# An encoder layer on eight cores: block 0's layer norm on VectorE two gaps later, four V slots throughout, and masked V tiles in buffers of their own

## The edit

Block 0's norm is applied on VectorE for all four row tiles (before for the last two), and each `ap1` comes two gaps later, with cast and transpose two gaps behind it (before, five for the first two tiles). V has four slots for all 192 blocks. The masked copy of a V tile is written to `vmt[j]`, which lies over `A2` and `Y2`, one product behind the store of the plain tile instead of five behind the eviction; the columns of ones in `vst` need no second setting, and the next eviction into `vst[j]` waits for the masking, not for the masked store. The load of block 0's `A2` and `Y2` waits for the masked stores. The fourth and seventh x1 buffers are swapped.

```diff
--- before.py
+++ after.py
@@ -24,7 +24,7 @@
 NB = NOWN // 512
 NX1, NX2 = 7, 3
 RATE, HOLD = 1.43, 30
-ON_DVE = ((0, 2), (0, 3))
+ON_DVE = ((0, 0), (0, 1), (0, 2), (0, 3))
 
 NKV = 18
 XSEQ = [(0, n) for n in range(2, 10)] + [(1, n) for n in (2, 3, 4, 5, 6, 7, 10, 11, 8, 9)] + [(0, n) for n in range(4, 10)]
@@ -35,15 +35,10 @@
 UNITS = [(c, h, hp) for c in range(2) for h in range(2) for hp in range(4)]
 NG = len(UNITS) * 24
 NBK = NG // 2
-NVX, VEND = NV + 2, 144
 
 
 def sl(start, n, step=1):
     return slice(start, start + (n - 1) * step + 1, step)
-
-
-def v_slot(bi):
-    return bi % NVX if bi < VEND else (bi - VEND) % NV
 
 
 def tally(keys):
@@ -107,7 +102,7 @@
             elif kind == "v":
                 self.defer(1, "stv", p)
                 if (c, n) in SHARED:
-                    self.defer(5, "vm", p)
+                    self.defer(1, "vm", p)
             elif kind == "u":
                 self.defer(1, "conv", i, j)
             elif kind == "gb":
@@ -271,7 +266,7 @@
         if 1 <= g <= NG:
             self.tl.append(("mul", g - 1))
         if g % 2 == 0 and g < NG:
-            while self.nv <= g // 2 + (NVX if self.nv < VEND else NV) - 2 and self.ready(self.nv // 12):
+            while self.nv <= g // 2 + 2 and self.ready(self.nv // 12):
                 self.tl.append(("vl", self.nv))
                 self.nv += 1
         if g == NG - 20:
@@ -294,7 +289,7 @@
             if self.nkq == 0 and self.avail and self.hold <= 16:
                 self.tl.append(("kq", 0))
                 self.nkq = 1
-            if self.nv < NVX - 1 and self.avail and self.hold <= 12:
+            if self.nv < 3 and self.avail and self.hold <= 12:
                 self.tl.append(("vl", self.nv))
                 self.nv += 1
         elif self.g >= NG + 4:
@@ -376,14 +371,7 @@
         for p in self.v_use:
             old = [q for q in self.v_use if prods[q][3] == prods[p][3] and self.v_use[q] == self.v_use[p] - 1 and q in self.vm]
             if old:
-                self.vm_before[p] = self.vm_use[old[0]]
-        self.vr = tally(p for p in evacs if p in self.vm_before)
-        self.v_prev, self.v_nuse, last = {}, {}, {}
-        for bi in range(NBK):
-            old = last.get(v_slot(bi))
-            self.v_prev[bi] = old
-            self.v_nuse[bi] = 1 if old is None else self.v_nuse[old] + 1
-            last[v_slot(bi)] = bi
+                self.vm_before[p] = self.vm[old[0]]
         self.cv = tally((t[1], t[2]) for t in tl if t[0] == "conv")
         self.ctile = {i: k for k, i in enumerate(t[1] for t in tl if t[0] == "hbg")}
         self.ctiles = list(self.ctile)
@@ -483,9 +471,9 @@
                 n = 2 * tt + half
                 self.take("mix", 0, tt, half, pair=(n + 1) % 3)
                 self.lead += [(2 * n + 1, ("mix", 0, tt, half)), (2 * n + 2, ("mxe", 0, tt, half))]
-            at = 4 * tt + 6
+            at = 4 * tt + 8
             self.lead.append((at, ("ap1", 0, tt)))
-            self.lead += [(at + (2 if (0, tt) in ON_DVE else 5), (op, 0, tt)) for op in ("cast", "tr")]
+            self.lead += [(at + 2, (op, 0, tt)) for op in ("cast", "tr")]
         self.lead += [(5, ("xl2", 0, 3)), (18, ("al", 1))] + [(2 * k - 4, ("wdl", k)) for k in range(6, 11)]
         self.lead.sort(key=lambda it: it[0])
         for tb in range(NB):
@@ -632,7 +620,6 @@
     ones = place(end1, "ones", [128, 2], BF16)
     mhalf = place(end1, "mhalf", [128, 8], F32)
     rs = ring(end1, "rs", 2, [8], F32)
-    xe = place(end1, "xe", [128, 8, 4], BF16)
     stats = ring(end1, "stats", 2, [2, 6], F32)
     mv = ring(end1, "mv", 2, [2], F32)
     sc = ring(end1, "sc", 2, [2], F32)
@@ -688,7 +675,9 @@
     spans["Kp1"] = (spans["a_Kp"][0] + 8192, spans["a_Kp"][1])
     row = lambda name: (name, [128, D], F32)
     wq_t, = over(("a_Qp", "a_Qp"), ("wq", [128, 2, 2048], BF16))
-    Vt += [over((name, name), ("Vx" + name, [128, 8, 192], BF16))[0][:] for name in ("a_Y2", "a_A2")]
+    vm_t, = over(("a_Y2", "a_Y2"), ("vm", [128, 2, 768], BF16))
+    vm_u, xe = over(("a_A2", "a_A2"), ("vmu", [128, 2, 768], BF16), ("xe", [128, 8, 4], BF16))
+    vmt = [t[:, i] for t in (vm_t, vm_u) for i in range(2)]
     fw0, fw1 = over(("Kp0", "Kp0"), ("fw0", [128, 4, 512], F32))[0], over(("Kp1", "Kp1"), ("fw1", [128, 4, 512], F32))[0]
     fx0, fx1 = over(("a_hb", "a_hb"), ("fx0", [128, 4, 513], F32), ("fx1", [128, 4, 513], F32))
     x2a, x2b = over(("xT0", "xT0"), row("x2a"), row("x2b"))
@@ -708,7 +697,7 @@
     x1h, = over(("a_At", "a_At"), row("x1h"))
     x1T, hT_hi = over(("a_PT", "a_PT"), ("x1T", [128, 8, 512], BF16), ("hThi", [128, 2, 512], BF16))
     x2 = [t[:] for t in (x2a, x2b, x2c)]
-    x1 = [t[:] for t in (x1a, x1c, x1d, x1h, x1e, x1f, x1g)]
+    x1 = [t[:] for t in (x1a, x1c, x1d, x1g, x1e, x1f, x1h)]
     x1b = lambda tb, tt: (x1bt if tb else x1bt0)[:, (4 * tb + tt) % 3]
     wr23, sg, ob = ([t[:, i] for i in range(2)] for t in (wr_t, sg_t, ob_t))
     hT = lambda f: hT_lo[:, f, :] if f < 20 else hT_hi[:, f - 20, :]
@@ -728,7 +717,7 @@
     vb_n = {}
     for bi in range(NG // 2):
         if attn_block(bi)[2] > 0:
-            vb_n[bi] = len([x for x in vb_n if v_slot(x) == v_slot(bi)]) + 1
+            vb_n[bi] = len([x for x in vb_n if x % NV == bi % NV]) + 1
     st_no = tally(P2.st_list)
     n_ym = len(P1.gb_use)
 
@@ -752,8 +741,8 @@
     s_wd = [sem("wd%d" % i) for i in range(NF // 2)]
     s_q = [sem("Q%d" % i) for i in range(2)]
     s_k = [sem("K%d" % i) for i in range(2)]
-    s_v = [sem("V%d" % i) for i in range(NVX)]
-    s_vb = [sem("Vb%d" % i) for i in range(NVX)]
+    s_v = [sem("V%d" % i) for i in range(NV)]
+    s_vb = [sem("Vb%d" % i) for i in range(NV)]
     s_ats = sem("stored_At")
     s_a2, s_y2 = sem("A2"), sem("Y2")
     s_x2 = [sem("x2_%d" % i) for i in range(NX2)]
@@ -764,7 +753,6 @@
     s_evA, s_evD = sem("evac_by_act"), sem("evac_by_dve")
     s_ved = sem("v_ones_set")
     s_vm = sem("v_masked")
-    s_vr = sem("v_ones_again")
     s_hbg = sem("h_edges_copied")
     s_cv = sem("conv_op_done")
     s_ym = sem("y_op_done")
@@ -963,9 +951,9 @@
                     g = t[1]
                     bi = g // 2
                     ui, blk, di, m = attn_block(bi)
-                    vsl, pt = v_slot(bi), PT[g % NPT]
+                    vsl, pt = bi % NV, PT[g % NPT]
                     w.wait_ge(s_mul, g + 1)
-                    w.wait_ge(s_v[vsl], 16 * P1.v_nuse[bi])
+                    w.wait_ge(s_v[vsl], 16 * (bi // NV + 1))
                     if di > 0:
                         w.wait_ge(s_vb[vsl], 16 * vb_n[bi])
                     if bi == 0:
@@ -1064,7 +1052,7 @@
                         if P1.v_use[p]:
                             w.wait_ge(s_vst[j], 16 * P1.v_use[p])
                         if p in P1.vm_before:
-                            w.wait_ge(s_vms[j], 16 * P1.vm_before[p])
+                            w.wait_ge(s_vm, P1.vm_before[p])
                         e.activation(out=vst[j][:].rearrange("p (a g w) -> p a g w", g=3, w=64)[:, :, 0:3:2, :], in_=bank(b).rearrange("p (a g w) -> p a g w", g=2, w=64), func=AF.Copy).then_inc(s_evA, 1)
                     else:
                         s, use = P1.st_slot[p]
@@ -1188,7 +1176,7 @@
                     if tb:
                         w.wait_ge(s_a1n, k - 1)
                     elif tt == 3:
-                        w.wait_ge(s_ats, 16 * len(UNITS))
+                        w.wait_ge(s_S, NG)
                     w.wait_ge(s_mmx, 2 * kk - 1)
                     e.scalar_tensor_tensor(out=zb[:, hsl], in0=pp[u][:, 0, :], scalar=rs[tb % 2][:, 2 * tt:2 * tt + 1], in1=x2[xs][:, hsl], op0=ALU.mult, op1=ALU.add).then_inc(s_mxd, 1)
                     w.wait_ge(s_mmx, 2 * kk)
@@ -1303,9 +1291,6 @@
                             e.tensor_scalar(out=v_ones(j), in0=v_ones(j), scalar1=vld[:, 0:1], scalar2=None, op0=ALU.mult).then_inc(s_ved, 1)
                         else:
                             e.memset(v_ones(j), 1.0).then_inc(s_ved, 1)
-                    if p in P1.vm_before:
-                        w.wait_ge(s_vms[j], 16 * P1.vm_before[p])
-                        e.memset(v_ones(j), 1.0).then_inc(s_vr, 1)
                     if P1.ev_eng[p] != "D":
                         continue
                     w.wait_ge(s_prod, p + 1)
@@ -1343,8 +1328,9 @@
                     w.wait_ge(s_const["vld"], 16)
                     w.wait_ge(s_init, 5)
                     w.wait_ge(*ev_sem(p))
-                    w.wait_ge(s_vst[j], 16 * (P1.v_use[p] + 1))
-                    e.tensor_scalar(out=vst[j][:], in0=vst[j][:], scalar1=vld[:, 0:1], scalar2=None, op0=ALU.mult).then_inc(s_vm, 1)
+                    if P1.vm_use[p] > 1:
+                        w.wait_ge(s_vms[j], 16 * (P1.vm_use[p] - 1))
+                    e.tensor_scalar(out=vmt[j][:], in0=vst[j][:], scalar1=vld[:, 0:1], scalar2=None, op0=ALU.mult).then_inc(s_vm, 1)
                 elif t[0] == "mul":
                     g = t[1]
```

(13 more changed lines are left out.)

## What the kernel has to compute

```python
def _layer(x, w_in, conv_w, g_attn, g_conv, w_o, ln1_g, ln1_b, w_gate, w_up, w_down, ln2_g, ln2_b):
    p = x @ w_in                       # 1024 -> q | k | v | u | gate_b | gate_c, 512 columns each
    attn = _mixed_dilated_attention(q, k, v)      # 8 heads of 64, (window, dilation) = (128,1), (512,4), (2048,16)
    conv = gate_b * conv3(gate_c * u)             # depthwise, centred
    mix = concat([_rmsnorm(attn, g_attn), _rmsnorm(conv, g_conv)]) @ w_o
    x = _layernorm(ALPHA * x + mix, ln1_g, ln1_b)
    ffn = (silu(x @ w_gate) * (x @ w_up)) @ w_down      # D_FF = 2816
    return _layernorm(ALPHA * x + ffn, ln2_g, ln2_b)
```

## Where the time went without the edit

| | |
|---|---|
| median of 3 runs (lowest to highest) | 3631.34 us (3192.65 to 3730.85) |
| time of the profiled execution | 3201.41 us |
| its span, slowest of 8 cores | 3199.9 us (3167.7 to 3199.9) |
| mean granted clock, by core | 0.991 to 0.995 |
| TensorE matmul busy | 3089.5 us (97%) |
| VectorE, ScalarE, GpSimd busy | 1550.3, 965.0, 1146.8 us |
| TensorE's share of the chain that ended last | 85% |
| DMA in that chain | 5% |
| TensorE busy from 1148 us on | 2042.1 of 2052 us |
| median time to landing of a V load, of a V store | 5.9 us, 6.4 us |

### Its profile

The page is one execution under the profiler, slowest core; times in us unless marked ns, Lnnn a source line. Parts: engine busy times, 40 slices in busy tenths (PEclk is TensorE's granted clock), DMA queues, the critical chain, the costliest instruction groups (busy, mean ns, idle before and its releaser), DMA issues.

```text
span 3199.9 us, 53607 instructions; the slowest of 8 cores (3167.7 to 3199.9 us)
## 1 busy us (share of the span) xinstructions
PE 3089.5 (97%) x18624; PEld 1499.0 (47%) x18624; DVE 1550.3 (48%) x2322; ACT 965.0 (30%) x1277; POOL 1146.8 (36%) x789
## 2 busy tenths in 40 slices
PE   7989899998998989999999999999999999999998
PEld 3435555554555434444444444444444444444443
DVE  2226678575777744334343443343434443434333
ACT  1117677775777511111111111111111111111110
POOL 1302233040365644343442543424424334244230
PEclk9999999999999999999999999999999999999999
DMA  9798788779689564543434435434353354343531
GB/s 191 128 211 210 168 193 177 191 169 214 151 199 213 163 172 119 184 145 109 168 122 152 142 99 178 145 109 167 118 163 135 106 172 144 116 161 112 171 109 70
DMA packets 364181, 493.27 MB, mean 154 GB/s; under 512 B 174224, under 2 KB 288912, under 8 KB 361488
## 3 DMA queue, kind: packets, MB, share of 16 engines
q1 hardware_dynamic: 228224, 355.81, 35.6%
q0 software_dynamic: 53088, 81.33, 13.8%
q10 hardware_dynamic: 82608, 52.71, 6.9%
HBM read 433.19 MB, written 99.61 MB: 167 GB/s over the span
## 4 chain that ended last, share of the span: by engine, by line
PE 85%; DMA 5%; SPq 2%; issue 2%; ACT 2%; DVE 2%; POOL 1%; ACTq 0%; DVEq 0%; POOLq 0%
PE ps L888 38%; PE ps L900 19%; PE ps L932 12%; PE ps L874 6%; PE ps L990 4%; PE ps L928 3%; PE ps L960 3%; DMA vs<-a_vst 2%; DMA a_win<-w_in 1%; DMA a_st<-w_o 1%; ACT a_PT L1105 1%; DMA a_Vt<-vs 1%; SPq L1599 0%; SPq L1651 0%; SPq L1648 0%
## 5 line engine op out<-in xcount | busy, mean ns | idle before, releaser
L932 PE MATMUL ps<-a_xT,a_win 128*128 128x512 bf16 x2624 | 615.2, 384 | 62.1 <-DVE a_hb L1316 20.6
L888 PE MATMUL ps<-c_x1T,a_win 128*128 128x512 bf16 x2816 | 625.5, 379 | 0.0
L888 PE MATMUL ps<-c_x1T,c_wr 128*128 128x512 bf16 x2784 | 619.0, 379 | 0.0
L1036 ACT ACTIVATE c_sg<-ps 128x512 f32<-128x512 f32 x352 | 210.4, 598 | 1255.5 <-PE ps L888 1255.5
L1232 DVE TENSOR_TENSOR c_hTlo<-ps,c_sg 128x512 bf16<-128x512 f32 x320 | 221.1, 691 | 736.0 <-PE ps L888 731.9
L888 PEld LDWEIGHTS ps<-c_x1T,a_win 128*128 128x128 bf16 x2816 | 274.9, 98 | 330.4
L1105 ACT ACTIVATE a_PT<-ps 128x1024 bf16<-128x1024 f32 x384 | 388.2, 1024 | 122.6 <-PE ps L960 115.1
L888 PEld LDWEIGHTS ps<-c_x1T,c_wr 128*128 128x128 bf16 x2784 | 271.8, 98 | 326.9
L932 PEld LDWEIGHTS ps<-a_xT,a_win 128*128 128x128 bf16 x2624 | 251.9, 98 | 350.7 <-issue 85.4
L1438 POOL TENSOR_TENSOR sc<-sc,mhalf 128x1 f32<-128x1 f32 x128 | 78.7, 615 | 838.9 <-DVE sc L1147 838.3
L1355 DVE TENSOR_TENSOR a_PT<-a_PT,a_et 128x1024 bf16<-128x1024 bf16 x384 | 316.1, 836 | 129.8 <-ACT a_PT L1105 127.5
(11 more groups left out here) (140 smaller groups left out, 2935.2 us busy)
## 6 DMA issues: line engine op xcount, KB each, us to landing
a_win<-wgu SPq DMA_DIRECT2D x176, 512.0 KB, 3.8
c_wr<-wgu SPq DMA_DIRECT2D x174, 512.0 KB, 3.8
a_Vt<-vs SPq DMA_DIRECT2D x196, 192.0 KB, 5.9
yo<-c_ob POOLq DMA_DIRECT2D x63, 512.0 KB, 3.3
a_xT<-xt POOLq DMA_DIRECT2D x23, 1026.0 KB, 16.6
vs<-a_vst SPq DMA_DIRECT2D x88, 192.0 KB, 6.4
a_Kp<-ks ACTq DMA_DIRECT2D x16, 1024.0 KB, 11.1
wgu<-w_gu POOLq DMA_DIRECT2D x22, 512.0 KB, 21.2
```

The lines of the kernel that those rows point to most:

```text
L888: mm = e.matmul(pp[u][:, g, :], lhsT=wr[wr_slot(gi)][:, g, k, :], rhs=x1T[:, k, :], start=k == 0, stop=k == 7, skip_group_check=True)
L932: mm = e.matmul(bank(b)[:, 0:4 if i < 0 else 512], lhsT=win[:, cb, k, j * 128:(j + 1) * 128], rhs=rhs, start=k == 0, stop=k == 7, skip_gro ...
L1036: e.activation(out=sg[f % 2][:], in_=pp[u][:, 0, :], func=AF.Silu).then_inc(s_sg, 1)
```

## Forecast, written ahead of the run

TensorE was taken as the bound, with room almost only in the first 1150 us. 9 + 8 - 4 = 13 us off 3201.4 us, or about 3180 from the lowest time; between them 3184 us, range 3166 to 3207.

## On the chip

The kernel needs nearly the same time, 0.3% more.

The change made the kernel slower by 0.3%: the ratio to the kernel before is 1.003, 95% interval [1.002, 1.004], about 9.6 us of 3196.55 (0.003 x 3196.55). The median of 22 runs is 3206.12 us against 3196.55 us of 22 runs of before; some executions of both have one die at a lower clock, and the ratio leaves these out. The forecast was 3184 us. The profiled execution of the change took 3213.92 us, near the upper end of such runs.

A forecast was written before the change was run, and what follows sets the result against it.

The forecast's parts named there:

- the masked tiles: At 205 to 240 and 335 to 372 us: masked V copies in own buffers win 9 of TensorE's 16.6 us idle.
- the norm of block 0: Switch to the second phase: VectorE's 5.5 us wait for GpSimd ends, saving 8 of TensorE's 17.3 us for the h product.
- the slots: V loads up to block 144: they start two blocks later, charged at 4 us more.
- still about four blocks in which to land: V loads with four slots: each still has about four blocks to land, so only 4 us are charged.
- two gaps of TensorE: TensorE idle 16.6 us in all, at 205 to 240 and 335 to 372 us; 9 us counted on.
- The other way out: Late V loads open gaps all through the attention: 5 us per 100 over 650 us, about 3216 us; no own chance given.

## Afterwards

### Why the prediction was wrong

The main cause of the measured 0.3% is the V slots. Four slots in place of six, alone in the old kernel, gave a ratio of 1.0029 [1.0016, 1.0042], the change gave 1.003, and with six slots given back from block 36 on, all else as changed, it was 0.9999 [0.9987, 1.001].

The forecast was a sum: 9 us less by the masked tiles, 8 us less by the norm of block 0, 4 us more by the slots, 13 us less in all. Measured were about 9.6 us more. The slots alone cost 0.29%, some 9 us, and set the sign; neither of the two gains showed in the time. So all three terms were mis-sized, by about 5, 9 and 8 us. That 3206.12 us still lies below the forecast's upper end of 3207 us is owed to the width of the range, not to the argument.

**The cost of the slots (forecast 4 us): the step that failed.** It went by the row of a stretch with four slots, 910 to 1000 us, where TensorE idled 10.4 us, and by "still about four blocks in which to land". The four blocks were right and too few. On the slowest core the 192 blocks take 864 us (235.8 to 1099.6 us), 4.5 us each. A load may start when the block four before its own is done, and from its issue to the moment TensorE wants it there are 15.4 us in the median, 15.5 us for the load issued at 333.80 us. With six slots it is two blocks more, 23.5 us in the median of the kernel before. The median V load lands after 5.1 us (6.2 before), but those in flight beside a burst (1 MB of x, one or two weight casts, often 1 MB of K) took up to 24.3 us on this core, and up to 26.3 us on core 1. Such loads are late with 15.4 us at hand and mostly in time with 23.5: TensorE waited 1.0 us for V loads with six slots and 26.6 us with four, in the mean of the cores, though in the kernel before, too, loads took up to 27.3 us (core 4). I should have asked for the longest landing, not the median. And 910 to 1000 us was the wrong yardstick: in the profiled runs hardly any wait at 820 to 1000 us is for a V load (0.5 us before, 0.3 after). The price sits in 205 to 400 and 540 to 820 us, 25.6 of the 26.6 us.

That the other traffic on the DMA engines is needed for this price is shown by leaving out the 22 copies that cast w_gate and w_up in HBM, which changes no V load: the wait for V loads fell from 26.6 to 6.5 us, and the two kernels came within 0.5 us (3172.4 us in three executions of the old one and 3172.9 in two of the changed one). A second part is the order of issue on SyncE's queue: behind stores that wait, a V load can go out after its slot is free. In the trace of the change the last load to land before each of the 57 waits of the eight cores was issued within 1 us of that in 36 cases, and up to 6.3 us late in the others; summed up, this lateness is about a third of the waiting, and it can account for no more. The Trainium skill says in "DMA: Bandwidth & Descriptors", Queues, rings and completion order, that each DMA engine takes turns, packet by packet, between the queue rows that have work for it. The trace fits that, though it does not show the order of packets: the V load issued at 333.80 us on SyncE's queue took 23.6 us while GpSimd's queue carried x and a cast and ScalarE's carried K.

**The masked tiles (forecast 9 us less).** Masked V tiles in buffers of their own were to end two gaps of TensorE. The mechanism was right: the masking no longer waits 8.57 us for a store, and the waits for stores at 205 to 400 us fell from 13.7 to 3.6 us. The size was not. With four slots, buffers of their own moved the ratio from 1.0029 to 1.004, inside the intervals: no gain in the time. The mean of the eight spans was 8.2 us above the kernel before with four slots alone and 5.8 us above it with the masks' buffers as well, a gain of 2.4 us that the slowest core does not have. In the stretches of the two gaps, 205 to 240 and 335 to 372 us, the DMA engines show a busy share of 1.01, and much of what the stores gave back at 205 to 400 us came again as waits for V loads, 0 before and 8.8 us after. Part of the relief of the stores wasn't the masks' at all: four slots alone, with masking in place, brought the waits for stores from 22.8 to 9.6 us.

**The norm (forecast 8 us less).** VectorE's wait for GpSimd's small product in the norm was to go, and TensorE's wait for the h product (gate_c times u on VectorE) to halve with it. The first came true: 5.5 us before, 0.8 us after. The second did not. The norm alone brought the wait for the h product from 17.9 to 15.8 us, 1.3 us of that came back as waits for evictions of gate_c and gate_b, and the time went from 3199.0 to 3198.8 us (two executions). VectorE's own order of work sets the switch, with GpSimd's conv passes in it. The timeline of the changed kernel just ahead of its longest wait at the switch:

```profile
1143.91 3.24 DVE L1206 SCALAR_TENSOR_TENSOR c_x1g<-c_x1g,mv,c_lnp 128x1024 f32<-128x1024 f32 x1 [0.82 <-POOL sc L1424]
1144.53 1.53 POOL L1487 TENSOR_TENSOR a_yst<-a_gbp,a_ct 128x512 bf16<-128x512 f32 x1
1146.04 1.68 POOL L1471 TENSOR_SCALAR a_ct<-a_hb,cwt 128x512 f32<-128x512 f32 x1
1147.26 1.53 DVE L1208 SCALAR_TENSOR_TENSOR c_x1g<-c_x1g,sc,c_lnp 128x1024 f32<-128x1024 f32 x1
1147.71 1.64 POOL L1474 TENSOR_SCALAR a_t<-a_hb,cwt 128x512 f32<-128x512 f32 x1
...
1149.49 1.26 POOL L1476 TENSOR_TENSOR a_ct<-a_ct,a_t 128x512 f32<-128x512 f32 x1
...
1150.86 0.75 DVE L1324 SCALAR_TENSOR_TENSOR a_ct<-a_hb,cwt,a_ct 128x512 f32<-128x512 f32 x1 [2.07 <-POOL a_ct L1476]
...
1151.53 0.68 DVE L1301 TENSOR_TENSOR a_hb<-ps,a_gcs 128x512 f32<-128x512 f32 x1
...
1152.36 1.87 PE L920 MATMUL ps<-a_xT,a_win 128*128 128x512 bf16 x4 [6.88 <-DVE a_hb L1301]
```

The h product (L1301) that frees TensorE's bank stands behind the two passes of the last row tile (L1206, L1208), and then behind GpSimd's conv passes (L1471, L1474, L1476), whose result VectorE takes up ahead of it (L1324). That moving rows of the norm to VectorE cannot shorten this is read from the timeline, not tested.

**The other way out.** The forecast named it as the strongest: gaps all through the attention, for about 3216 us. It was this one, in two stretches instead of all of it. The forecast put it outside its range; it deserved a place inside.

Three things stay open. Buffers of their own for the masked tiles beside six slots from the first block were not tried: both want the same SBUF space. Why fewer V slots also shorten the waits for stores is not shown, and neither is why the cores of one execution differ so much (below).

### What to carry to other kernels

A ring of load buffers is sized by the longest landing next to the bursts of the other queues, not by the median; count the time from "slot free" to "wanted" (here about 15.5 us with four slots and 23.5 us with six, against loads of up to 24 to 27 us by core). Where the DMA engines are full, a wait taken away tends to come back as the next one: before crediting it, ask what else is under way in that stretch. And the buffers that such a gain is bought with have a price of their own: here two V slots, which is the whole loss. Where the metric is the slowest of eight cores, look at the mean of the cores as well: it shows gains and losses that the slowest core hides.

### What the runs showed of the hardware that was not expected

- A gap costs more than itself. The ten attention matmuls behind the 8.32 us wait at 357.66 us took 1.86 us, ten such at 340.96 us 1.05 us; the granted clock was 1.00 in 336 to 346 us and 0.50, the lower of its two levels, in 356 to 360 us, right behind the wait. In 205 to 240 us it was 0.86 with 8.65 us idle (35 - 26.35) before the change, and 1.00 when that gap was closed; so on every core, 0.85 to 0.91 before and 1.00 after.
- Waits for loads and waits for stores trade places: with two V slots less and nothing else changed, TensorE's waits for store buffers fell from 22.8 to 9.6 us while those for V loads rose from 1.0 to 21.9.
- 22 copies that no compute engine waits for in the attention cost 24 us of 3198: without them the ratio was 0.9926 [0.9897, 0.9954]. All of it lies in phase 1: the time behind the last projection product was 2052.9 us with them and 2052.7 without, in the mean of the cores.
- Neighbouring cores differ. In the profiled run of before, cores 0 and 1 took 3169.5 and 3190.3 us, cores 4 and 5 3185.6 and 3199.9 us; without the casts cores 0 and 1 took 3165.0 and 3156.1 us. Which of two neighbours is the slow one changes: in another execution of before cores 0 and 1 took 3193.6 and 3172.8 us. In the changed kernel the waits for V loads ran from 11.4 us (core 7) to 40.1 us (core 2). The metric sees the slowest core alone: with six slots from block 36 the mean over the cores fell by 4.8 us and the time by 0.5 us.
- The same VectorE pass of 128x1024 with two SBUF tensors took 1.28 us at 1137.54 us and 3.24 us at 1143.91 us, where GpSimd's passes run beside it; and GpSimd's conv pass took 0.69 us at 1114.31 us, beside a VectorE pass with one input, and 1.68 us there. The Trainium skill, "SBUF — State Buffer", Who interferes with whom, has a VectorE instruction with two SBUF inputs contend with a GpSimd instruction that reads SBUF. These durations fit that.
